# Moving sample taps, boundary taps and the gated product of a recurrence from VectorE to POOL, and two gate-branch weight tiles behind the LRU gates

### Which function is being tuned?

```python
def trunk(x, pos, ret_states, conv_states, lru_states, ...):
    for layer in range(DEPTH):                       # DEPTH = 2
        x = layer_norm(ALPHA * x + 0.5 * swiglu(x, ffn1_w_in[layer], ffn1_w_out[layer]), ...)
        if layer % N_MIXERS == 0:
            m, s = retention_mixer(...)
        else:
            m, cb, h = rglru_mixer(...)
        x = layer_norm(ALPHA * x + m, ln_g[layer, 1], ln_b[layer, 1])
        x = layer_norm(ALPHA * x + 0.5 * swiglu(x, ffn2_w_in[layer], ffn2_w_out[layer]), ...)

def rglru_mixer(x, conv_buf, h0, w_in, conv_w, conv_b, w_a, b_a, w_i, b_i, lam, w_out):
    gate_br, xb = jnp.split(x @ w_in, 2, axis=-1)    # x (B, T, 1024), w_in (1024, 2 * 1280)
    gate_br = jax.nn.gelu(gate_br, approximate=True)
    xp = jnp.concatenate([conv_buf.astype(xb.dtype), xb], axis=1)
    xc = conv_b + sum(conv_w[j] * xp[:, j:j + T] for j in range(CONV_W))   # CONV_W = 4
    xcb = xc.reshape(B, T, LRU_BLOCKS, LRU_BS)       # 8 blocks of 160
    r = jax.nn.sigmoid(jnp.einsum('btni,nij->btnj', xcb, w_a).reshape(B, T, D_RNN) + b_a)
    i = jax.nn.sigmoid(jnp.einsum('btni,nij->btnj', xcb, w_i).reshape(B, T, D_RNN) + b_i)
    log_a = -LRU_C * r * jax.nn.softplus(-lam)
    a = jnp.exp(log_a)
    u = jnp.sqrt(-jnp.expm1(2.0 * log_a)) * (i * xc)
    # h_t = a_t * h_(t-1) + u_t along t, from h0
    h_last, hs = lax.scan(step, h0, (a, u))
    y = (gate_br * hs) @ w_out
    return y, new_buf, h_last
```

### Which lines change?

The sample columns' three convolution taps become a multiplication and an addition each, on POOL with a small temporary. The taps that reach over the start of a half are formed on POOL in two small tiles and added by one operation of VectorE. The folding of the sample state into the scan's inputs goes to POOL, with one temporary for each chunk. The product of Gelu's output and the scan's result goes to POOL. In the second half of the channels the last two gate-branch tiles (chunks 7, 8 and 9) come after the LRU gates, and the scans of the first thread get priority -1.1 in place of -0.5.

```diff
--- before.py
+++ after.py
@@ -522,8 +522,10 @@
     ffn("f1", 1)
     for hf in range(2):
         items.extend(("recx", k, 1024 * len(REC_PAIRS[k])) for k in range(hf * 3, hf * 3 + 3))
-        items.extend(("recg", k, 1024 * len(REC_PAIRS[k])) for k in range(hf * 3, hf * 3 + 3))
+        first, last = (range(3), range(0)) if hf == 0 else (range(3, 4), range(4, 6))
+        items.extend(("recg", k, 1024 * len(REC_PAIRS[k])) for k in first)
         items.extend(("recgate", hf * 2 + k, 128 * len(GATE_TILES)) for k in range(2))
+        items.extend(("recg", k, 1024 * len(REC_PAIRS[k])) for k in last)
     items.extend(("recout", k, 2048) for k in range(5))
     ffn("f2", 1)
     return items
@@ -667,6 +669,9 @@
         onesf_t = sb("onesf", [128, 128], F32)
         hc_t = sb("hc", [128, RC], F32)
         cc_t = sb("cc", [128, RC, 3], F32)
+        bnd_t = sb("bnd", [128, RC, 3], F32)
+        bn2_t = sb("bn2", [128, RC, 3], F32)
+        bnd_b = [Buf(f"bnd{i}") for i in range(RC)]
         fp_t = [sb(f"fp{i}", [128, 2, CN + SCOL], F32) for i in range(NFP)]
         zq_t = [sb(f"zq{i}", [128, CN], BF16) for i in range(NZQ)]
         sa_t = [sb(f"sa{i}", [128, CN], BF16) for i in range(4)]
@@ -1469,8 +1474,9 @@
             C["xps"] = (regC.alloc([RC, SG * 7], F32), [regC.buf(f"xps{i}") for i in range(RC)])
             C["lrs"] = (regC.alloc([RC, SG], F32), regC.buf("lrs"))
             C["lro"] = (regC.alloc([RC, SG], F32), regC.buf("lro"))
-            C["t8"] = (regC.alloc([SG], F32), regC.buf("t8"))
+            C["t8"] = (regC.alloc([RC, SG], F32), [regC.buf(f"t8_{i}") for i in range(RC)])
             C["pre"] = Ev()
+            C["XT"] = Pool("xt", [(regC.alloc([SCOL], F32), regC.buf(f"xt{i}")) for i in range(3)])
             shared["rec"] = C
 
             def go():
@@ -1493,8 +1499,14 @@
                 yield stt("dve", x[:, s:CN], p[:, 0:CN - s], cw[3 - s], x[:, s:CN], MUL, ADD, (pb, ptab_b, xbuf), (xbuf,))
             yield lambda: conv_seq[F] == g * 2 + ci
             if not first:
-                for s in (1, 2, 3):
-                    yield stt("dve", x[:, 0:s], cc_t[:, F, 3 - s:3], cw[3 - s], x[:, 0:s], MUL, ADD, (cc_b[F], ptab_b, xbuf), (xbuf,))
+                bt, bb = bnd_t[:, F, :], bnd_b[F]
+                yield ts("pool", bt[:, 0:3], cc_t[:, F, 0:3], cw[0], None, MUL, None, (cc_b[F], ptab_b), (bb,))
+                b2 = bn2_t[:, F, :]
+                yield ts("pool", b2[:, 0:2], cc_t[:, F, 1:3], cw[1], None, MUL, None, (cc_b[F], ptab_b), (bb,))
+                yield ts("pool", b2[:, 2:3], cc_t[:, F, 2:3], cw[2], None, MUL, None, (cc_b[F], ptab_b), (bb,))
+                yield tt("pool", bt[:, 0:2], bt[:, 0:2], b2[:, 0:2], ADD, (bb,), (bb,))
+                yield tt("pool", bt[:, 0:1], bt[:, 0:1], b2[:, 2:3], ADD, (bb,), (bb,))
+                yield tt("dve", x[:, 0:3], x[:, 0:3], bt, ADD, (bb, xbuf), (xbuf,))
             yield cp("dve", cc_t[:, F, :], p[:, CN - 3:CN], (pb,), (cc_b[F],))
             PS.put(it)
             conv_seq[F] = g * 2 + ci + 1
@@ -1508,7 +1520,11 @@
                 xv = x[:, CN:CN + SCOL].rearrange("p (b t) -> p b t", b=SG)
                 yield act(xv, xp[:, :, 3:7], AF.Identity, (xpb, ptab_b), (xbuf,), bias=PT("conv_b", F), scale=cw[3])
                 for j in (2, 1, 0):
-                    yield stt("dve", xv, xp[:, :, j:j + 4], cw[j], xv, MUL, ADD, (xpb, ptab_b, xbuf), (xbuf,))
+                    xt = yield C["XT"]
+                    tv = xt[0].rearrange("p (b t) -> p b t", b=SG)
+                    yield ts("pool", tv, xp[:, :, j:j + 4], cw[j], None, MUL, None, (xpb, ptab_b), (xt[1],))
+                    yield tt("pool", xv, xv, tv, ADD, (xt[1], xbuf), (xbuf,))
+                    C["XT"].put(xt)
             yield cp("pool", xcb[0], x, (xbuf,), (xcb[1],))
             ev.on = True
 
@@ -1543,10 +1559,10 @@
                 yield C["pre"]
                 a0 = a[:, CN:n].rearrange("p (b t) -> p b t", b=SG)[:, :, 0]
                 u0 = u[:, CN:n].rearrange("p (b t) -> p b t", b=SG)[:, :, 0]
-                t8, t8b = C["t8"]
-                yield tt("dve", t8, a0, C["lrs"][0][:, F, :], MUL, (ab, C["lrs"][1]), (t8b,))
-                yield tt("dve", u0, u0, t8, ADD, (ub, t8b), (ub,))
-                yield mset("dve", a0, 0.0, (ab,))
+                t8, t8b = C["t8"][0][:, F, :], C["t8"][1][F]
+                yield tt("pool", t8, a0, C["lrs"][0][:, F, :], MUL, (ab, C["lrs"][1]), (t8b,))
+                yield tt("pool", u0, u0, t8, ADD, (ub, t8b), (ub,))
+                yield mset("pool", a0, 0.0, (ab,))
             yield lambda: lru_seq[F] == g * 2 + ci
             yield Op("dve", lambda e: e.tensor_tensor_scan(out=hs, data0=a, data1=u, initial=hc_t[:, F:F + 1], op0=MUL, op1=ADD),
                      (ab, ub, hc_b[F]), (fb,), 0.1 + n * 0.0022)
@@ -1557,7 +1573,7 @@
                 yield cp("pool", C["lro"][0][:, F, :], hs[:, CN:n].rearrange("p (b t) -> p b t", b=SG)[:, :, DEC_T - 1], (fb,),
                          (C["lro"][1],))
             yield evg
-            yield tt("dve", gh, gh, hs, MUL, (fb, ghb), (ghb,))
+            yield tt("pool", gh, gh, hs, MUL, (fb, ghb), (ghb,))
             FP.put(fp)
             evf.on = True
 
@@ -1585,8 +1601,8 @@
                 if hf == 1:
                     for fo in range(5):
                         yield evf[fo]
-                for kind in ("x", "g"):
-                    for k in range(hf * 3, hf * 3 + 3):
+                def block(kind, ks):
+                    for k in ks:
                         w, wb = yield from getw(th)
                         itS = None
                         for m, F in enumerate(REC_PAIRS[k]):
@@ -1605,6 +1621,8 @@
                             else:
                                 sc.spawn(rec_gelu(th, F, it, itS, m * 32, gh, ghb[F], evg[F], lastS), -1)
                         th.pos += 1
+                yield from block("x", range(hf * 3, hf * 3 + 3))
+                yield from block("g", range(3) if hf == 0 else range(3, 4))
                 wa, wab = yield from getw(th)
                 i1 = th.pos + 1
                 if ci == 1:
@@ -1636,8 +1654,10 @@
                         yield evr[fo]
                     for fo in range(5):
                         F = hf * 5 + fo
-                        sc.spawn(rec_scan(th, g, F, at[:, fo, :], abs_[fo], xcs[fo], gh[:, F, :], ghb[F], evg[F], evf[F]), -0.5 + 0.01 * fo)
+                        sc.spawn(rec_scan(th, g, F, at[:, fo, :], abs_[fo], xcs[fo], gh[:, F, :], ghb[F], evg[F], evf[F]), -0.5 - (0.6 if ci == 0 else 0) + 0.01 * fo)
                 sc.spawn(scans(), -0.5)
+                if hf == 1:
+                    yield from block("g", range(4, 6))
             zc, zcS, after = begin_ln(th, idx, False, g, 1)
             yield from out_pass(th, RC, lambda k: (gh[:, k, 0:CN], ghb[k], evf[k]),
                                 (lambda k: (gh[:, k, CN:n], ghb[k], evf[k])) if th.samp else None, False, zc, zcS)
```

### Where does the old version spend its time?

One profiled execution on the slowest core, in us unless ns is written; L12 is line 12 of the kernel. 1 busy time (PEld: TensorE's weight loads), 2 busy tenths in 40 slices (PEclk: granted clock), 3 DMA queues, 4 the chain that ended last, 5 costly groups with the idle time before them and its releaser, 6 DMA issues.

```text
span 3545.7 us, 54546 instructions; the slowest of 8 cores (3535.3 to 3545.7 us)
## 1 busy us (share of the span) xinstructions
PE 3130.7 (88%) x19104; PEld 1470.1 (41%) x19104; DVE 1459.3 (41%) x2637; ACT 1076.9 (30%) x1829; POOL 708.9 (20%) x916
## 2 busy tenths in 40 slices
PE   5999789778999987799989998888799999768996
PEld 2444334334444443344444443333344444323443
DVE  2217444543141158731231275445411521877213
ACT  1114332342131147421231143334311311673112
POOL 1012122220120124400210222223102102233011
PEclk9999898779999998899999998888899999988998
DMA  7442344544434423334464424444344344231441
GB/s 154 72 72 49 115 98 90 131 106 72 72 54 78 72 40 58 62 50 74 92 155 72 78 42 133 128 123 116 71 72 72 60 72 66 47 58 33 73 72 55
DMA packets 106955, 284.59 MB, mean 80 GB/s; under 512 B 16320, under 2 KB 16960, under 8 KB 106432
## 3 DMA queue, kind: packets, MB, share of 16 engines
q0 software_dynamic: 53280, 191.13, 32.0%
q1 hardware_dynamic: 53408, 89.98, 7.7%
HBM read 427.51 MB, written 44.65 MB: 133 GB/s over the span
## 4 chain that ended last, share of the span: by engine, by line
PE 80%; DVE 5%; issue 5%; DMA 4%; ACT 4%; SPq 0%; POOL 0%; DVEq 0%; ACTq 0%; POOLq 0%
PE ps L716 80%; DMA s_regC<-sret 2%; DVE s_xa L751 2%; DMA s_xa<-xT 1%; ACT s_regC L745 1%; ACT s_fp L745 1%; DMA ret_s<-s_regC 1%; ACT s_xb L745 1%; DVE s_regC L756 1%; ACT L745 1%; PE ps L726 1%; ACT s_regB L745 1%; DVE s_fp L1551 0%; SPq L156 0%; DVE s_regB L756 0%
## 5 line engine op out<-in xcount | busy, mean ns | idle before, releaser
L716 PE MATMUL ps<-s_xb,s_wb 128*128 128x512 bf16 (+1 forms) x10944 | 1739.3, 317 | 166.0 <-ACT s_xb L745 90.4
L716 PEld LDWEIGHTS ps<-s_xb,s_wb 128*128 128x128 bf16 x10944 | 820.1, 98 | 1072.8 <-issue 243.8
L156 POOL DMA_DIRECT2D s_wb<-wts x370 | 202.9, 548 | 1974.6 <-PE ps L716 1820.8
L745 ACT ACTIVATE s_sa<-ps 128x512 bf16<-128x512 f32 (+2 forms) x376 | 219.0, 583 | 1005.7 <-PE ps L716 1005.5
L716 PE MATMUL ps<-s_regB,s_wb 128*128 128x32 bf16 (+1 forms) x3856 | 510.0, 283 | 7.8 <-ACT s_fp L745 4.6
L716 PE MATMUL ps<-s_regA,s_wb 128*128 128x512 bf16 x1928 | 448.9, 381 | 44.0 <-DVE s_regA L751 38.9
L716 PEld LDWEIGHTS ps<-s_regB,s_wb 128*128 128x128 bf16 x3856 | 251.4, 98 | 270.1 <-issue 38.5
L751 DVE TENSOR_TENSOR s_regB<-ps,s_sa 128x512 bf16<-128x512 f32 (+2 forms) x200 | 131.4, 657 | 547.5 <-PE ps L716 526.9
L751 DVE TENSOR_TENSOR s_regA<-ps,s_sa 128x512 bf16<-128x512 f32 x176 | 121.7, 692 | 456.4 <-PE ps L716 449.1
L745 ACT ACTIVATE s_zq<-s_xa 128x512 bf16<-128x512 f32 x192 | 121.1, 631 | 591.8 <-DVE s_xa L756 478.0
L716 PEld LDWEIGHTS ps<-s_regA,s_wb 128*128 128x128 bf16 x1928 | 180.9, 98 | 250.4 <-issue 53.3
(11 more groups left out here) (115 smaller groups left out, 2139.6 us busy)
## 6 DMA issues: line engine op xcount, KB each, us to landing
s_wb<-wts POOLq DMA_DIRECT2D x354, 512.0 KB, 5.3
s_regC<-sret SPq DMA_DIRECT2D x128, 256.0 KB, 3.8
ret_s<-s_regC SPq DMA_DIRECT2D x128, 256.0 KB, 2.5
s_xa<-xT SPq DMA_DIRECT2D x32, 256.0 KB, 9.6
yT<-s_regA SPq DMA_DIRECT2D x16, 256.0 KB, 3.8
yT<-s_regB SPq DMA_DIRECT2D x16, 256.0 KB, 2.2
s_wb<-wts POOLq DMA_DIRECT2D x8, 416.0 KB, 5.0
s_regC<-rot SPq DMA_DIRECT2D x2, 1056.0 KB, 22.8
```

The lines of the kernel that those rows point to most:

```text
L156: self.prog[eng].append(("o", lambda e, o=out, i=in_: e.dma_start(out=o, in_=i), d.h, 16))
L716: ins = e.matmul(out, l, r, start=(start and i == 0), stop=(stop and i == n - 1))
L745: return e.activation(out=out, in_=in_, func=func, **kw)
```

### How fast was the old version?

| quantity | value |
|---|---|
| time, median of 3 | 3546.13 us (3545.93 to 3552.31) |
| profiled execution, time / span of slowest core | 3547.24 us / 3545.7 us |
| TensorE (PE) busy | 3130.7 us, 88% |
| VectorE (DVE) busy | 1459.3 us, 41% |
| ScalarE (ACT) busy | 1076.9 us, 30% |
| POOL busy | 708.9 us, 20% |
| PE on the chain that ended last | 80% |
| PE busy in 1350 to 1400 us | 35.70 us of 50 |
| DVE busy in 1300 to 1350 us / 3050 to 3100 us | 47.28 / 48.91 us of 50 |
| POOL busy in the same stretches | 19.38 / 19.40 us of 50 |

### Did it help?

Slower: a run takes 1.3% more time than it did.

The change made the kernel slower: its time is 1.0131 of that of the kernel before, 95% interval 1.0114 to 1.0149. The profiled execution took 3597.89 us against 3547.24 us. (The median of all five executions was 3768 us, because in three of them the cores of one die had a lower clock than the other cores; such executions are left out of every ratio here.)

The account below looks back on a forecast made before the run. TensorE was taken to bound the kernel nearly everywhere, the vector side holding it up in the recurrence. Per group, gains of 6 and 4 us less 4 us gave net 6, 12 for two: 3534 us, 8 times in 10 between 3513 and 3557.

Parts of the forecast that it names:

- Earlier scans of the first half of the tokens: In the recurrence, earlier first-half scans together with less VectorE work were to gain 4 us per group.
- POOL's late results: In the recurrence, results arriving later from POOL were to cost 4 us per group.
- the bad case: POOL fills up, second-half casts and products come late: 7 us lost per group, about 3560 us; slower had chance 0.22.
- The sum of durations: POOL's added work per group: 20 products, 26 us, and 140 to 190 tiny operations, about 50 us.
- VectorE gets 30 us a group off: Products (14 us), sample taps (8), boundary taps and folding (11) leave VectorE, less about 3 us for joining additions.
- the 11 us put on boundary taps and folding: VectorE time per group that moving boundary taps and state folding to POOL was to save: some 11 us.
- The 140 us given for VectorE in the busy 150 us: VectorE's work in the busy 150 us of a group's recurrence, put at some 140 us before the change.
- Moved tiles fill the wait ahead of the output pass: Gate-branch products moved behind the gates, up to 20 us, fill TensorE's 19.3 us wait; counted as 6 us gain per group.
- The thinner cover: Moved tiles leave less TensorE work between convolution and gates; for this only 6 us of gain per group was counted.
- POOL's price for the product, 1.3 us: Each gated product on POOL was to take about 1.3 us in 32 bits, against about 0.7 us on VectorE.

### Why was the prediction wrong?

Predicted was a gain to 3534 us, 12 us less than before, with a range of 3513 to 3557 us. Measured was a loss of 1.31%, about 50 us in the profiled executions (3547.24 to 3597.89 us).

**The main cause.** The waits in which the changed kernel loses its time are those of a lost stagger of its two threads (one for each half of the tokens). Before the change, scans of one thread stood on VectorE between convolutions of the other. In the changed kernel ten scans, five of each thread, stand in one block, with the second thread's next convolutions behind them. TensorE writes that thread's products into its output memory, PSUM, then waits 43.3 us in the first group and 43.5 us in the second for a convolution to free a bank of it. The second thread is then so late that, by the timeline, it has nothing to offer while the first one's layer norm runs: another 19.4 us in each group. TensorE's idle time between 1280 and 1600 us is 93.1 us (320 less the busy 226.9), against 62.8 us before. From the first product of one group's recurrence to that of the next, TensorE needs 27.0 us more than before (1764.75 against 1737.79 us), about half of the whole loss. That this order is enough by itself is shown: with only the scan priority changed, and no operation on another engine, the kernel took 1.0152 of the time before, with waits of 37.8 and 19.5 us; with priority and tiles but nothing more for POOL it took 1.0128, against 1.0131 for the whole change.

**A second cause, hidden behind the first.** The work on POOL is also enough by itself. With all of it on POOL but every instruction at its old place, so that the threads stayed staggered, the kernel took 1.0214 of the time before. TensorE then waited 22.8 us for the last product (19.3 us before) and 16.0 us for casts, VectorE 19.6 us for boundary taps, ScalarE 19.4 us for buffers that products on POOL held. Scheduled freely, without tiles and priority, the same work cost 1.0095, because the scheduler answered it with a bunched order too (nine scans in one block). The two costs don't add. In the bunched block TensorE is idle anyhow, and one engine paces ten scans: VectorE with 37.48 of 40 us if it keeps the work, POOL with 31.36 of 34 us if it doesn't. So in the changed kernel neither the old priority (1.0114) nor the product back on VectorE (1.0098) repairs much. Two things stay open. Not tried were the parts of POOL's work one by one in the old order, so which of taps, folding and product costs most there isn't known. And no run had the tiles and POOL's work together in the old order, so what a restored stagger alone would give back in the changed kernel isn't measured.

The steps of the prediction, one by one:

- *Earlier scans of the first half of the tokens help.* This failed, and it is the step behind the main cause. With VectorE's relief it was put at 4 us a group in favour; alone the priority cost 1.52%. The first thread's five scans did come early (done by 1350 us, where the last of them began at 1377 us before), but what they overtook was the second thread's convolutions, which let TensorE go on.
- *POOL's late results cost 4 us a group; in the bad case a group loses 7 us in all.* Mis-sized by far. With every instruction at its old place the cost was 2.14%, about 38 us a group (76 us of 3550, halved). The sum of durations was good: 76 us a group expected, 68.8 us of busy time measured (137.5 halved). What the sum left out is that this work stands in chains: a product holds a buffer for which a square root waits, a boundary holds up a convolution, on an engine that takes its list in order. How the 38 us divide among these isn't shown.
- *VectorE gets 30 us a group off.* The durations of what left VectorE add up to 38.2 us a group, those of the new joining additions to 3.4 us, so 34.8 us; the 11 us put on boundary taps and folding were about 16. Yet its busy time fell by only 17 us (33.9 halved). The remaining operations grew beside POOL's: in the first group a scan of 512 columns went from a mean of 1346 ns to 1665 ns, and the product with the square root, 512 wide, from 760 to 915 ns, while a scan of 544 columns went from 1683 to 1578 ns. All durations together fell by 29.8 us a group. The rest is a matter of counting: records of neighbouring instructions overlap, and busy time counts an overlap once. Before, VectorE's durations add up to 1541.2 us for 1459.3 us of busy time, after to 1481.7 us for 1425.4 us. The 140 us given for VectorE in the busy 150 us were 127.6 (47.28, 39.64 and 40.70).
- *Moved tiles fill the wait ahead of the output pass, 6 us a group.* Alone they cost 0.28%: that wait was 21.1 us in the first group and 17.2 in the second instead of 19.3 and 19.5, and ahead of the gates TensorE waited 14.8 and 17.6 us where it had waited 9.1 and 9.2. The thinner cover there was named, and weighed too lightly.
- *The form of the sum.* The prediction took the order of before as given and moved items inside it. The scheduler makes a new order for each cost and priority, and here a change of order with no duration changed cost more than the whole predicted gain of 12 us: about 54 us (1.52%).

POOL's price for the product, 1.3 us, was rightly read. The lines for the two threads in the trace after; the three numbers behind the count are the shortest, median and longest duration in ns:

```profile
L756 POOL TENSOR_TENSOR s_regA<-s_regA,s_fp x10: 1147/1154/2163, 1342.4 to 1438.4; 128x512 bf16<-128x512 bf16 x10
...
L756 POOL TENSOR_TENSOR s_regB<-s_regB,s_fp x10: 1215/1222/2133, 1410.9 to 1514.3; 128x544 bf16<-128x544 bf16 x10
```

VectorE had needed 0.718 us for the wider one, so by the median POOL takes 1.7 times as long. The Trainium skill, GPSIMD Engine Reference, section 4.1 (Engine selection), puts two-input elementwise work at about twice VectorE's time; the trace agrees roughly.

### What carries over to other kernels?

Where two threads of work cover each other's waits, a priority or a cost that changes who goes first can be worth more than the work moved: print each engine's order before and after and look whether the stagger is still there, above all for the instructions that free PSUM banks. Judge an offload by the queue that it joins and by what each item holds while it waits, not by the free share of the engine. When two parts of a change each give the full loss, expect that undoing either one alone repairs little, and test each part also in the old order.

### What did the hardware show?

VectorE and POOL slow each other down when both read SBUF. In the stretch from 1395 to 1445 us of the kernel after, where POOL was nearly full, the groups of VectorE by form read (busy us, mean ns):

```profile
L1567 DVE TENSOR_TENSOR_SCAN s_fp<-s_regC,s_hc,s_regA 128x512 f32<-128x512 f32 x5 | 9.5, 1891 | 0.4
...
L756 DVE TENSOR_TENSOR s_regA<-s_regA,s_fp 128x512 f32<-128x512 f32 x5 | 5.6, 1113 | 5.0 <-ACT s_fp L750 5.0
```

The shortest scan of that shape in the kernel before took 1267 ns. With tiles and priority alone, where the scans stand in the same kind of block and POOL was busy 20.88 of 40 us, the five scans of this shape in the block had a mean of 1273 ns; there it was the product with the square root that grew, to a mean of 1469 ns. Two pairs from the timelines of the kernel after (start and length in us) show single cases:

```profile
1407.70 2.59 DVE L1567 TENSOR_TENSOR_SCAN s_fp<-s_regC,s_hc,s_regB 128x544 f32<-128x544 f32 x2 [0.29 <-POOL s_regC L780]
1409.18 1.09 POOL L777 COPY s_hc<-s_fp 128x1 f32<-128x1 f32 x1 [1.31 <-DVE s_fp L1567]
...
1420.84 2.15 DVE L1567 TENSOR_TENSOR_SCAN s_fp<-s_regC,s_hc,s_regA 128x512 f32<-128x512 f32 x1
1420.87 1.04 POOL L756 TENSOR_TENSOR s_fp<-s_regC 128x512 f32<-128x512 f32 x1
```

The copy of one column ends with the scans, at 1410.3 us, after 1.09 us; other such copies took 0.18 us. In the second pair POOL's square has its shortest length and the scan has 0.88 us more than its 1.27. The Trainium skill, SBUF — State Buffer, section "Who interferes with whom", says that a VectorE instruction with two SBUF inputs contends with a POOL instruction that reads SBUF, one of them standing still until the other is through. The trace agrees with it in both pairs. It isn't new with the change: the copies of a single column took 174 to 1177 ns in the first group of the kernel after, and 182 to 1260 ns before.

The granted clock of TensorE was 0.51 between 1407 and 1441 us, where it ran nothing, close to the lower of its two levels (1.2 GHz), and 0.97 between 1350 and 1400 us, where it was busy for 46.32 us.
